# Gate rows as plain fp32 products on column tiles, and a new order of the first projections

### Which function is being tuned?

```
h = rms_norm(x, norm_mix)
fq, fk, fv, ff, gq, gk, gv, ga, gb, gz = split(h @ w_in)      # D = 1024
lf   = log_sigmoid(ff + b_forget)                              # 8 gate rows
beta = sigmoid(gb)                                             # 4 gate rows
g    = -exp(gdn_a_log) * softplus(ga + gdn_dt_bias)            # 4 gate rows
fox_out = attention(fq, fk, fv, decay from cumsum(lf))
cq, ck, cv = silu(causal_conv(gq, gk, gv)), cq and ck l2-normalised
o = gated_delta(cq, ck, cv, g, beta);  o = rms_norm(o) * silu(gz)
x = x + concat(fox_out, o) @ w_out
h2 = rms_norm(x, norm_ffn);  gate, up = split(h2 @ w_up)
x = x + (silu(causal_conv(gate)) * up) @ w_down
y = rms_norm(x, norm_final)
```

### Which lines change?

- The gate rows are no longer split: one fp32 product per input tile, with 32 weight columns, input tile k on column tile k mod 4 of the array. The four partial sums land on 128 PSUM rows; ScalarE copies them to SBUF and one fp32 product with a 0/1 matrix adds them and spreads them over the 96 rows.
- For each group of tokens the order is: first unit, gate products, second unit, sum of the gate rows, token-norm sum. Before, the second unit came after all three groups.
- The first unit is loaded in two halves, between the pieces of x; ScalarE and VectorE split x and the first unit's halves in the order in which they land, and the first two units are both split ahead of the second group of x. The own-token input is loaded earlier.
- VectorE takes the products out group by group: first unit, second unit, gate rows.
- In the dense part GpSimd adds the eight squares, and one product with ones follows, after the second product instead of the first.
- 38 idle products instead of 26 at the start.

```diff
+WG_COLS, WG_TILES = 32, 4
...
 BELOW_WG, BELOW_A_T = 2768, 30
 
 
-PROJ = [(t, g) for g in range(NG) for t in ("gate", 0)]
-PROJ += [(u, g) for u in range(1, len(TILES)) for g in (range(NG) if u in WIDE_UNITS else range(1))]
+PROJ = [(t, g) for g in range(NG) for t in (0, 1, "gate")]
+PROJ += [(u, g) for u in range(2, len(TILES)) for g in (range(NG) if u in WIDE_UNITS else range(1))]
 PROJ_AT = {key: r for r, key in enumerate(PROJ)}
 PBANKS = 4
 FIRST_BANKS = (0, 1, 2, 3, 5, 6, 7)
 X_PIECES = (((0, 2), (2, 4), (4, KC)), ((0, 4), (4, KC)), ((0, KC),))
-WARM_UP = 26
+WARM_UP = 38
 SQ_ACT = 4
 
 
...
     for g in range(NB):
         for h in range(FH):
             c[g * BASE + g * FH + h, CONST["value_of"].start + h] = 1.0
+    for first in range(0, P, WG_COLS):
+        for col, n, row in ((0, FH, R_F), (0, FH, R_F + FH), (FH, GH, R_A), (FH + GH, GH, R_A + GH), (FH + GH, GH, R_B)):
+            for i in range(n):
+                c[first + col + i, CONST["gate_rows"].start + row + i] = 1.0
     c[0:FH, CONST["takes_hi"]] = 1.0
     c[FH:2 * FH, CONST["takes_lo"]] = 1.0
     c[:, CONST["lane"]] = np.arange(P)[:, None] % 16
...
 
         def wait_low(eng, wi):
 
-            eng.wait_ge(S["w_lo_ready"] if wi else S["w_lo_first"], wi or 2)
+            if wi < 2:
+                eng.wait_ge(S["w_lo_first"], wi + 2)
+            else:
+                eng.wait_ge(S["w_lo_ready"], wi - 1)
 
         def wait_used(eng, u):
 
...
 
         @block.sync
         def _(sp):
-            def load_x(g):
-                for piece, (a, b) in enumerate(X_PIECES[g]):
-                    sp.dma_start(x_in[g][:, a:b], t["x"][g][:, a:b]).then_inc(x_in_sem[g][piece], 16)
+            def load_x(g, piece):
+                a, b = X_PIECES[g][piece]
+                sp.dma_start(x_in[g][:, a:b], t["x"][g][:, a:b]).then_inc(x_in_sem[g][piece], 16)
 
             def row_need(steps, name):
                 sp.wait_ge(steps.sem, steps.at(name))
...
                 sp.dma_start(blocks[pair * P // 2:(pair + 1) * P // 2], a_dram[pair].rearrange("n b j i -> (n b) j i")).then_inc(a_loaded, 16)
 
             sp.dma_start(wg_raw, t["wg"]).then_inc(S["wg_in"], 16)
-            load_x(0)
-            for u in range(UNITS):
+            load_x(0, 0)
+            sp.dma_start(slot(0)[:, 0:KC // 2], t["units"][0][:, 0:KC // 2]).then_inc(S["unit_half_in"], 16)
+            load_x(0, 1)
+            sp.dma_start(slot(0)[:, KC // 2:], t["units"][0][:, KC // 2:]).then_inc(unit_in[0], 16)
+            load_x(0, 2)
+            sp.dma_start(slot(1), t["units"][1]).then_inc(unit_in[1], 16)
+            load_x(1, 0)
+            sp.dma_start(consts[:], t["consts"]).then_inc(S["consts_in"], 16)
+            load_x(1, 1)
+            load_x(2, 0)
+            for u in range(2, UNITS):
                 if RING <= u < LAST_RING:
                     wait_used(sp, u - RING)
                 elif u >= LAST_RING + DENSE_RING:
...
                     sp.dma_start(slot(u), t["units"][u]).then_inc(unit_in[u % RING], 16)
                 else:
                     sp.dma_start(slot(u), t["units"][u]).then_inc(dense_in[(u - LAST_RING) % DENSE_RING], 16)
-                if u == 0:
-                    load_x(1)
-                    sp.dma_start(consts[:], t["consts"]).then_inc(S["consts_in"], 16)
-                    load_x(2)
-                if u == 1:
+                if u == 2:
+                    sp.dma_start(h_own, t["x_own"]).then_inc(S["own_in"], 16)
+                if u == RING - 1:
                     sp.dma_start(keep, t["keep"]).then_inc(S["keep_in"], 16)
                     sp.dma_start(pad_mask, t["pad_mask"]).then_inc(S["keep_in"], 16)
                     sp.dma_start(gconv[:], t["gconv"]).then_inc(S["conv_in"], 16)
...
                     sp.dma_start(page_of[:], t["pages"]).then_inc(S["page_in"], 16)
                 if u in BLOCKS_AFTER:
                     blocks_transfer(BLOCKS_AFTER.index(u))
-                if u == RING - 1:
-                    sp.dma_start(h_own, t["x_own"]).then_inc(S["own_in"], 16)
                 if u == LAST_RING + 7:
                     sp.wait_ge(x_done, of_head(len(LEVELS) - 1, GH - 1))
                     sp.dma_start(x_res, t["x_own"][:, :, CTX:]).then_inc(S["res_in"], 16)
...
                 pool.tensor_tensor(w_lo[:, wi % 2], slot(WIDE_UNITS[wi]), w_hi[:, wi % 2].bitcast(F32), ALU.subtract).then_inc(S["w_lo_ready"], 1)
 
             for g in range(NG):
-                if g == NG - 1:
-                    low_parts(1)
                 pool.wait_ge(x_in_sem[g][-1], 16)
                 if g:
                     pool.wait_ge(S["x_summed"], g)
...
             pool.wait_ge(row_dve.sem, row_dve.at("scored"))
             gather("cache_v", past, "v_in")
 
+            for pair in range(KC // 2):
+                pool.wait_ge(S["mid_squared"], 2 * pair + 2)
+                pool.tensor_tensor(x_sq2[:, 2 * pair], x_sq2[:, 2 * pair], x_sq2[:, 2 * pair + 1], ALU.add)
+                pool.drain()
+                if pair:
+                    ins = pool.tensor_tensor(x_sq2[:, 0], x_sq2[:, 0], x_sq2[:, 2 * pair], ALU.add)
+                    pool.drain()
+            ins.then_inc(S["mid_added"], 1)
             for f in range(FT):
                 pool.wait_ge(S["gate_out"], f + 1)
                 pool.tensor_copy(f_tail[:, f, 0:HALO], f_ext[:, f % 2, P:P + HALO])
...
                         mm = pe.matmul(out[:, 0:OWNC], slot(key)[:, k], h_own[:, k], start=k == 0, stop=k == KC - 1)
                 mm.then_inc(S["proj_done"], 1)
 
+            def gate_products(g):
+
+                r = PROJ_AT["gate", g]
+                if proj_before(r):
+                    pe.wait_ge(S["proj_out"], proj_before(r))
+                pe.wait_ge(S["wg_ready"], 1)
+                for k in range(KC):
+                    q = k % WG_TILES
+                    mm = pe.matmul(ps[q * WG_COLS:(q + 1) * WG_COLS, proj_bank(r), 0:GRP], wg[:, k], x_in[g][:, k], start=k < WG_TILES, stop=k >= KC - WG_TILES)
+                mm.then_inc(S["gate_raw"], 1)
+
+            def gate_rows_summed(g):
+
+                if g == 0:
+                    pe.wait_ge(S["consts_in"], 16)
+                pe.wait_ge(S["gate_copied"], g + 1)
+                pe.matmul(ps[0:GROWS, proj_bank(PROJ_AT["gate", g]), 0:GRP], const("gate_rows"), gate_part[:, group(g)], start=True, stop=True).then_inc(S["proj_done"], 1)
+
             def sums(g):
                 pe.wait_ge(S["x_summed"], g + 1)
                 if g:
                     pe.wait_ge(S["rstd_ready"], g)
-                else:
-                    pe.wait_ge(S["consts_in"], 16)
                 pe.matmul(ps[:, 4, 0:GRP], ones, x_sum, start=True, stop=True).then_inc(S["sums_done"], 1)
 
             def key_sums(h):
...
             for _ in range(WARM_UP):
                 pe.matmul(ps[0:FT4 * NH, 4, 0:FT4 * NH], zeros, zeros, start=True, stop=True)
             for g in range(NG):
-                project("gate", g)
                 project(0, g)
-                if g:
-                    sums(g - 1)
-            for u in range(1, len(TILES)):
+                gate_products(g)
+                project(1, g)
+                gate_rows_summed(g)
+                sums(g)
+            for u in range(2, len(TILES)):
                 kind, h = TILES[u]
                 for g in range(NG if u in WIDE_UNITS else 1):
                     project(u, g)
-                    if (u, g) == (1, 1):
-                        sums(NG - 1)
                     if (kind, g) == ("fk", 0):
                         coupled(h)
                     if (kind, h, g) == ("gk", 2, 0):
...
                             pe.wait_ge(S["x_normed"], max(k, OUT_BANKS.index(0)) + 1)
                         mm = pe.matmul(ps[:, 2 * (f % 2) + y, 0:cols.stop - cols.start], slot(u)[:, k], h_ffn[:, k, cols], start=k == 0, stop=k == KC - 1)
                     mm.then_inc(S["up_done"], 1)
-                    if f == 0 and y == 0:
-                        for n in range(KC):
-                            pe.wait_ge(S["mid_squared"], n + 1)
-                            mm = pe.matmul(ps[:, 4, 0:MIXC], ones, x_sq2[:, n], start=n == 0, stop=n == KC - 1)
-                        mm.then_inc(S["mid_summed"], 1)
+                    if f == 0 and y == 1:
+                        pe.wait_ge(S["mid_added"], 1)
+                        pe.matmul(ps[:, 4, 0:MIXC], ones, x_sq2[:, 0], start=True, stop=True).then_inc(S["mid_summed"], 1)
 
             def square_sum(n):
                 pe.wait_ge(S["y_squared"], n + 1)
...
                 wait_unit(act, u)
                 if wi >= 2:
                     act.wait_ge(S["proj_done"], proj_end(WIDE_UNITS[wi - 2]))
-                if wi == 0:
-                    copy(w_hi[:, 0, 0:KC // 2], slot(0)[:, 0:KC // 2]).then_inc(S["w_hi_ready"], 1)
-                    copy(w_hi[:, 0, KC // 2:], slot(0)[:, KC // 2:]).then_inc(S["w_hi_ready"], 1)
```

(112 more changed lines are left out.)

### What does the profiler show before the change?

One profiled execution on the slowest core, in us unless ns is written; L12 is line 12 of the kernel. 1 busy time (PEld: TensorE's weight loads), 2 busy tenths in 40 slices (PEclk: granted clock), 3 DMA queues, 4 the chain that ended last, 5 costly groups with the idle time before them and its releaser, 6 DMA issues.

```text
span 505.2 us, 9682 instructions; the slowest of 8 cores (502.0 to 505.2 us)
## 1 busy us (share of the span) xinstructions
PE 480.0 (95%) x3919; PEld 459.0 (91%) x3919; DVE 257.2 (51%) x627; ACT 193.1 (38%) x346; POOL 119.7 (24%) x162
## 2 busy tenths in 40 slices
PE   6899999999999999999998699899999999999995
PEld 6899998989989999999985488788989999999995
DVE  2865989648766323214123447466456656562002
ACT  4595794656595243002116416424141000002101
POOL 1232302143253211178866070000000000000000
PEclk8799999999999999999999989999999999999999
DMA  8961223022320242310029400429689999997601
GB/s 214 293 199 43 85 83 76 9 84 84 84 70 15 83 114 96 65 61 1 1 70 116 134 1 4 167 92 302 199 293 312 299 290 289 293 292 264 251 4 42
DMA packets 28908, 69.18 MB, mean 137 GB/s; under 512 B 11208, under 2 KB 13520, under 8 KB 28480
## 3 DMA queue, kind: packets, MB, share of 16 engines
q1 hardware_dynamic: 28112, 64.05, 42.5%
q0 software_dynamic: 320, 4.23, 2.7%
q10 hardware_dynamic: 432, 0.28, 0.2%
HBM read 65.84 MB, written 2.72 MB: 136 GB/s over the span
## 4 chain that ended last, share of the span: by engine, by line
PE 70%; POOLq 8%; issue 7%; ACT 5%; DVE 4%; POOL 2%; DMA 2%; DVEq 1%; ACTq 1%; SPq 0%
PE ps L1141 16%; PE ps L189 8%; PE ps L190 8%; PE ps L191 8%; PE ps L1162 8%; POOLq L568 4%; POOLq L571 3%; PE ps L672 3%; PE ps L1074 2%; PE ps L1093 2%; DMA k_fox<-in_x 2%; PE ps L892 2%; PE ps L1108 2%; PE ps L734 1%; PE ps L1086 1%
## 5 line engine op out<-in xcount | busy, mean ns | idle before, releaser
L189 PE MATMUL ps<-x_hi,w_hi 128*128 128x342 f32 x384 | 125.6, 327 | 1.4 <-DVE ext L1480 1.1
L190 PE MATMUL ps<-x_lo,w_hi 128*128 128x342 f32 x384 | 122.8, 320 | 0.0
L191 PE MATMUL ps<-x_hi,w_lo 128*128 128x342 f32 x384 | 122.6, 319 | 0.0
L1141 PE MATMUL ps<-h_ffn,dense_ring 128*128 128x131 f32 (+1 forms) x704 | 79.4, 275 | 0.0
L1141 PEld LDWEIGHTS ps<-h_ffn,dense_ring 128*128 128x128 f32 x704 | 79.2, 191 | 0.0
L189 PEld LDWEIGHTS ps<-x_hi,w_hi 128*128 128x128 f32 x384 | 72.5, 189 | 2.2 <-DVE ext L1480 1.3
L190 PEld LDWEIGHTS ps<-x_lo,w_hi 128*128 128x128 f32 x384 | 72.6, 189 | 0.4
L191 PEld LDWEIGHTS ps<-x_hi,w_lo 128*128 128x128 f32 x384 | 72.5, 189 | 0.0
L549 POOL TENSOR_TENSOR w_lo<-ring,w_hi 128x1024 fp32r<-128x1024 f32 x15 | 37.3, 2488 | 130.7 <-ACT w_hi L1173 130.7
L1518 DVE SCALAR_TENSOR_TENSOR kv_gdn<-ext,gconv,kv_gdn 128x1028 f32<-128x1028 f32 x24 | 41.9, 1748 | 5.8 <-ACT kv_gdn L1173 4.6
L1162 PE MATMUL ps<-f_act,dense_ring 128*128 128x129 f32 x352 | 40.0, 274 | 0.0
(11 more groups left out here) (316 smaller groups left out, 780.7 us busy)
## 6 DMA issues: line engine op xcount, KB each, us to landing
dense_ring<-in_units SPq DMA_DIRECT2D x70, 512.0 KB, 5.4
ring<-in_units SPq DMA_DIRECT2D x32, 512.0 KB, 5.8
v_fox<-in_x SPq DMA_DIRECT2D x2, 684.0 KB, 13.2
owned<-in_x SPq DMA_DIRECT2D x1, 1368.0 KB, 20.5
k_fox<-in_x SPq DMA_DIRECT2D x2, 342.0 KB, 5.9
k_fox<-in_x SPq DMA_DIRECT2D x1, 684.0 KB, 9.2
consts<-in_consts SPq DMA_DIRECT2D x1, 540.5 KB, 15.4
v_fox<-in_x_own SPq DMA_DIRECT2D x1, 536.0 KB, 18.6
```

The source lines that it names most:

```text
L189: pe.matmul(out, w_hi, a_hi, start=first, stop=False)
L190: pe.matmul(out, w_hi, a_lo, start=False, stop=False)
L191: return pe.matmul(out, w_lo, a_hi, start=False, stop=last)
L1141: mm = pe.matmul(ps[:, 2 * (f % 2) + y, 0:cols.stop - cols.start], slot(u)[:, k], h_ffn[:, k, cols], start=k == 0, stop=k == KC - 1)
```

### What were the times without the change?

| | us |
|---|---|
| time, median of 3 (range) | 504.93 (503.80 to 505.76) |
| the profiled execution's own time | 506.99 |
| its span, slowest core (all cores) | 505.2 (502.0 to 505.2) |
| busy: PE, VectorE, ScalarE, GpSimd | 480.0, 257.2, 193.1, 119.7 |

### What did the forecast say?

TensorE is 95% busy, but from about 46 to 84 us the gate chain of waits was taken to set the end. About -0.4 us there and -1.6 us in the dense part gave -2.0: 503.0 us, range 499.8 to 506.5.

### What happened to the run time?

New time over old: 0.994, so faster.

The changed kernel took 502.1 us (median) beside 504.74 us of the kernel before: ratio 0.994, 95% interval 0.9918 to 0.9962. Measured once more in a later set it stood at 0.991 (0.9891 to 0.9928). One of the six executions of the changed kernel was a slow one (521.19 us, with the cores of one die at granted clocks of 0.89 to 0.94) and is left out of the ratio; the other five have a median of 501.41 us.

A forecast was written before the change was run, and what follows sets the result against it.

The forecast's parts named there:

- the gate chain, not TensorE's work, sets the end of the head: Around 46 to 84 us, waits from the third token-norm sum through rstd and gate rows back to TensorE set the end.
- The third sum 0.3 us later: First projections: gate groups save 4.1 us, the second unit's third group adds 3.8, the late x about 0.6; net +0.3.
- the 0.6 us of the estimate: Loading of x: the half unit loaded between its pieces delays the last piece by about 0.6 us.
- The gate operation of VectorE shorter, one more unit taken out ahead of it: VectorE's gate rows: operation near 1.4 us instead of 2.75, -1.3; one more unit evacuated ahead, +0.6.
- The dense part 1.6 us: Dense part: 16 instructions become 2, saving 1.6 us on a busy TensorE; GpSimd adds finish under the second product.
- the sum of 2.0 us: Whole kernel: about -0.4 us from the gate-chain stretch and -1.6 us from the dense part make -2.0 us.

### Why the prediction came out right, and which of its steps did not

The change makes the kernel faster by 0.6% (0.994, interval 0.9918 to 0.9962; 0.991 in a second set), because it saves time in two separate places, the first projections (the head) and the dense part. The new head, with the dense part put back as it was, stood at 0.9935 of the kernel before; the dense edit alone at 0.9975; multiplied they make 0.991. What makes the head a gain is that the fp32 gate products overlap almost fully on the four column tiles (16 instructions in 1.36 us): with all of them on one tile the changed kernel took 1.0146 of the time before, a loss. The other edits of the head, the order of the units and loads and the 38 idle products, were not run apart.

- **That the gate chain, not TensorE's work, sets the end of the head: right, but for where it leaves TensorE.** The prediction read that the chain leaves TensorE at the third token-norm sum and comes back at 84 us through rstd, VectorE and ScalarE. With one GpSimd operation put beside a single VectorE operation of that chain, and TensorE's work untouched, the stretch from the third sum to the last wide product grew from 211.9 to 213.7 us. In the changed kernel TensorE even waits 2.2 us for ScalarE near 61 us, which it did not before; behind that wait seven cores ran six microseconds at a mean granted clock of 0.72 to 0.76 and one at 1.00, and the stretch still took 211.8 to 212.0 us on all eight. But the chain now leaves TensorE not at the third sum but at the third group of gate products: on every core ScalarE comes to the sum only 0.3 us after it has ended.
- **The third sum 0.3 us later: wrong in sign, by two terms of the sum.** A gate group was put at 1.8 us between the bounds of 1.2 (four tiles overlap) and 2.4 (two do); it took 1.3, 1.5 us less over three groups. The Trainium skill, "TensorEngine Tiling (Array Packing)", section "Key Properties", says that different tiles can run their matmuls in parallel; the trace agrees, with 1.36 us for 16 instructions on four tiles against 4.79 on one. Against it, the last piece of the first x, ahead of which both halves of the first unit are now loaded, was late by more than the 0.6 us of the estimate: TensorE resumed on it at 15.6 and 15.0 us (medians over the cores of the two profiled executions) instead of 14.3. That the halves alone caused this is not shown, as no run put their load back. With these two terms put right the forecast of 0.3 later becomes 0.5 and 1.1 earlier; the sum came 0.6 and 0.9 us earlier (45.55 and 45.25, before 46.15).
- **The gate operation of VectorE shorter, one more unit taken out ahead of it: right in kind, the first mis-sized.** The operation took 0.81 us, not 1.4, against 2.75 before, since GpSimd's split of the third weights no longer runs beside it; with a GpSimd operation put back beside it, it took 2.54 us. The Trainium skill, "SBUF — State Buffer", section "SBUF: two separate sides", says that VectorE and GpSimd share one port pair as a lock: a GpSimd instruction, or for one a VectorE instruction in a two-port mode, holds it to its end if it starts first, and the other blocks. The trace agrees in that the VectorE operation, which started 0.02 us after GpSimd's, ended 0.55 us behind it. What stands ahead of the operation grew by 0.8 us, near the 0.6 forecast: from the third sum's start (45.91 before, 45.21 after, on the slowest cores) to the operation's start (50.17 and 50.24) it was 4.3 us and is 5.0. But 0.3 us of it is a step that the prediction did not have: ScalarE works in order, the second group's rstd now waits behind the copy of the third gate group (40.90 and 42.67 us), and the third's, behind it, is ready 3.4 us after the sum's start instead of 3.1. The other 0.5 us is the unit more that VectorE takes out. Net, the stretch is 0.9 us shorter on all cores (212.8 to 211.9), where the prediction had 0.7.
- **The dense part 1.6 us: right.** The up projection (first up product to first down product) fell from 80.8 to 79.3 us on all cores, and the edit alone was worth 0.25%. GpSimd's adds finished 1.4 us ahead of the product that reads them (375.74 and 377.10 us on the slowest core).
- **What the prediction left out: the wait near 283 us.** TensorE waits there for GpSimd's running sums, 0.5 to 4.9 us according to the core, and where the wait is long (3.1 us and more) the next 10 us run at a mean granted clock of 0.60 to 0.72, and behind seven of the eight waits under 1 us at 1.00. The time from the last wide product to the state chain then lies between 61.6 and 70.7 us, and the slowest core of an execution is one with a long wait. With idle products in that wait the kernel took 0.986 of the time before instead of 0.991, and the spread of that stretch fell from 6.6 to 1.7 us. It is scatter upon the change, but not free of it: in the five executions with the new head and no idle products the stretch took 64.8 to 66.1 us on the mean core, in both with the old head 67.2 and 67.8. The three terms ahead of it and behind it (third sum 0.6 to 0.9, chain 0.9, dense 1.5) come to 3.0 to 3.3 us, the measured gain is 3.0 to 4.5 us; how much of the rest is this stretch, and why TensorE waits less there with the new head, the runs do not show.

So the sum of 2.0 us came out low: by a gate group taken 0.5 us too long, three times, by the gate operation of VectorE taken 0.6 us too long, and perhaps by this stretch. The late x and ScalarE's order took some of it back. That errors of both signs left the time within 1 to 2 us of the forecast is in part luck; the range, which reached 3.2 us below it, was wide enough for the rest.

### What carries over to other kernels?

Look for the chain that comes back to the busy engine, and count a change by how it moves that chain: here a VectorE operation made 1.7 us longer lengthened the stretch by 1.8 us, though TensorE had the same products to do. A slower clock behind a wait costs nothing where TensorE would wait again anyway (at 63 us), and lengthens the run where it would not (at 283 us). Where another engine's operation is slower than its like in the same profile (2.75 and 1.2 us), look for a GpSimd operation beside it before calling it its cost. And judge a small change by sharp stretches of all cores (212.8 against 211.9 on each) as well as by the time, which the core with the longest wait sets.

### What did the runs show of the hardware that I had not expected?

- Four column tiles of 32 gave an almost full overlap for fp32, though each product is two instructions in order on the same tile: 16 instructions in 1.36 us on four tiles, 4.79 on one. In the kernel before, 32 instructions of 130 columns on two tiles had taken 1.96 us, where 16 of 131 columns took 1.97 untiled; that did not tell whether the two instructions of a product would hold up the next tile.
- A wait of TensorE 2.2 us longer than on another core (3.11 and 0.89) cost as much again right behind it: the eight small products and the 32 that followed ran 0.8 and 1.4 us longer (1.85 and 3.36 us, beside 1.03 and 1.96). Idle products that filled the wait shortened an eight-core program by 2.7 us (medians of 502.44 and 499.74).
